# A mixture-of-experts kernel whose first expert's job is made 64 rows wide instead of 128

### What is the reference?

```python
D_MODEL, SEQ, D_FF, N_EXPERTS, TOP_K_EXPERTS = 1024, 256, 3584, 8, 2

def swiglu(h, w_gate, w_up, w_down):
    return (jax.nn.silu(h @ w_gate) * (h @ w_up)) @ w_down

def moe_swiglu(h, router, we_gate, we_up, we_down):
    logits = (h @ router).astype(F32)
    top_val, top_idx = lax.top_k(logits, TOP_K_EXPERTS)
    gates = jax.nn.softmax(top_val, axis=-1)
    dense_gate = jnp.sum(jax.nn.one_hot(top_idx, N_EXPERTS, dtype=F32) * gates[..., None], axis=-2)
    out = jnp.zeros_like(h)
    for e in range(N_EXPERTS):
        out = out + dense_gate[..., e:e + 1].astype(h.dtype) * swiglu(h, we_gate[e], we_up[e], we_down[e])
    return out

for layer in range(2):
    x = mixer_block(x, *mix_params[layer])
    h = rmsnorm(x, ffn_norms[layer])
    x = x + (swiglu(h, *ffn_params[0]) if layer == 0 else moe_swiglu(h, *ffn_params[1]))
return rmsnorm(x, final_norm)
```

### What does the change do?

Expert 0's first job becomes a narrow one. VectorE's ranking, picking, placing and job tables move from the wide pass into the narrow pass of job 0, and the small matrix `fold`, which a narrow pass needs, is made ahead of them. If expert 0 has more than 64 rows, rows 65 to 192 go to an additional wide job and rows 193 and up to an additional narrow one; for the other experts the thresholds stay as they are, and an additional pair still consists of one wide and one narrow job. The pass counters shift by one, since there is one wide pass fewer and one narrow pass more. ScalarE's main sequence is changed as VectorE's is.

```diff
                             if c == FF_CHUNKS - 1 and job is not None:
                                 gathered_high(job + 1, narrow_next=True)
 
-            def narrow_pass(n0, s0, pair, job):
-
-                done = pair * FF_CHUNKS
+            def narrow_pass(n0, s0, passes, job, narrow_next=False, ahead=0):
+
+                done = passes * FF_CHUNKS
                 for i in range(len(FFN)):
-                    split_hi(n0 + i, s0 + i, job=job)
-                    if i == 2:
+                    if i >= ahead:
+                        split_hi(n0 + i, s0 + i, job=job if has_last(job) else None)
+                    if has_last(job) and i == 2:
                         y_high(job)
                     for c in range(FF_CHUNKS):
                         if LAST_GATE[c] == i - 2:
...
                             act.wait_ge(pair_ready, done + (c + 1))
                             nc.scalar.activation(narrow_activations(c)[:, 0, :, :], narrow_act.rearrange("p (f n) -> p f n", f=4), ACT.Copy).then_inc(pair_hi_ready, 1)
                             if c == FF_CHUNKS - 1:
-                                gathered_high(job + 1, narrow_next=False)
+                                gathered_high(job + 1, narrow_next)
 
             def y_high(job):
 
...
                             y_low(job)
                         if i == 6:
                             add_scattered(job)
-                    if job is not None and not has_last(job):
-                        if i == 3:
-                            rank_experts()
-                        if i == 4:
-                            pick_jobs()
-                        if i == 6:
-                            place_jobs()
-                        if i == 8:
-                            job_table()
                     if job is not None:
                         if i == 9:
                             turn_slots(job)
...
                             if c == FF_CHUNKS - 1 and job is not None:
                                 gathered_low(job + 1, narrow_next=True)
 
-            def narrow_pass(n0, s0, pair, job):
-
-                done = pair * FF_CHUNKS
+            def narrow_pass(n0, s0, passes, job, narrow_next=False, ahead=0):
+
+                done = passes * FF_CHUNKS
                 for i in range(len(FFN)):
-                    split_lo(n0 + i, s0 + i, job=job)
-                    if i == 2:
-                        y_low(job)
-                    if i == 6:
-                        add_scattered(job)
+                    if i >= ahead:
+                        split_lo(n0 + i, s0 + i, job=job if has_last(job) else None)
+                    if has_last(job):
+                        if i == 2:
+                            y_low(job)
+                        if i == 6:
+                            add_scattered(job)
+                    else:
+                        if i == 3:
+                            make_fold()
+                            rank_experts()
+                        if i == 4:
+                            pick_jobs()
+                        if i == 6:
+                            place_jobs()
+                        if i == 8:
+                            job_table()
                     if i == 9:
                         turn_slots(job)
                     if i == 12:
-                        make_slots(job + 1, narrow_next=False)
+                        make_slots(job + 1, narrow_next)
                     for c in range(FF_CHUNKS):
                         if NARROW_TURN_AFTER[c] == i - 3:
                             dve.wait_ge(silu_t_ready, done + (c + 1))
...
                             dve.wait_ge(pair_hi_ready, done + (c + 1))
                             v.tensor_tensor(lo, narrow_act.rearrange("p (f n) -> p f n", f=4), hi, ALU.subtract).then_inc(pair_lo_ready, 1)
                             if c == FF_CHUNKS - 1:
-                                gathered_low(job + 1, narrow_next=False)
+                                gathered_low(job + 1, narrow_next)
 
             def gathered_low(job, narrow_next):
                 for b in range(2):
...
                 then(v.tensor_reduce(rank, above, AX.X, ALU.add))
                 then(v.tensor_scalar(mask_key, rank, EXPERTS - 1.5, None, ALU.is_lt))
                 then(v.scalar_tensor_tensor(narrow, rank, FIRST_PAIRS - 1.5, mask_key, ALU.is_gt, ALU.mult))
-                v.scalar_tensor_tensor(over_narrow, total, float(NARROW), narrow, ALU.is_gt, ALU.mult)
+                then(v.scalar_tensor_tensor(over_narrow, total, float(NARROW), narrow, ALU.is_gt, ALU.mult))
+                v.tensor_scalar(over_narrow[:, 0:1], total[:, 0:1], float(NARROW + P), None, ALU.is_gt)
                 then(v.tensor_scalar(over_wide, total, float(P), None, ALU.is_gt))
+                then(v.tensor_scalar(over_wide[:, 0:1], total[:, 0:1], float(NARROW), None, ALU.is_gt))
 
             def pick_jobs():
 
...
                 then(v.tensor_scalar(key, wide_rank, 2.0, EXPERTS - 1.0, ALU.mult, ALU.add))
                 v.tensor_tensor(extra_of, extra_of, over_narrow, ALU.mult)
                 then(v.tensor_tensor(key, key, over_wide, ALU.mult))
-                then(v.tensor_tensor(extra_of, extra_of, key, ALU.add))
-                for a, b, of in ((0, EXPERTS, job_of), (EXPERTS, JOB_COLUMNS, extra_of)):
-                    last = v.tensor_tensor(pick[:, a:b, :], of.unsqueeze(1).to_broadcast([P, b - a, EXPERTS]),
-                                           count_up[:, a:b].unsqueeze(2).to_broadcast([P, b - a, EXPERTS]), ALU.is_equal)
+                for a, step, of in ((0, 1, job_of), (EXPERTS, 2, key), (EXPERTS + 1, 2, extra_of)):
+                    b = EXPERTS if step == 1 else JOB_COLUMNS
+                    n = len(range(a, b, step))
+                    last = v.tensor_tensor(pick[:, a:b:step, :], of.unsqueeze(1).to_broadcast([P, n, EXPERTS]),
+                                           count_up[:, a:b:step].unsqueeze(2).to_broadcast([P, n, EXPERTS]), ALU.is_equal)
                 then(last)
 
             def place_jobs():
...
                     then(v.tensor_tensor(product, source.unsqueeze(2).to_broadcast([P, TT, JOB_COLUMNS, EXPERTS]), by_tile, ALU.mult))
                     then(v.tensor_reduce(table, product, AX.X, ALU.add))
                 extras = place[:, :, EXPERTS:].rearrange("p t (i s) -> p s t i", s=2)
-                v.tensor_scalar(extras[:, 0, :, :], extras[:, 0, :, :], -float(P), None, ALU.add)
-                then(v.tensor_scalar(extras[:, 1, :, :], extras[:, 1, :, :], -float(NARROW), None, ALU.add))
+                of_first = pick[:, EXPERTS:, 0].rearrange("p (i s) -> p s i", s=2)
+                for s, (offset, more) in enumerate(((-P, P - NARROW), (-NARROW, -P))):
+                    place_of = extras[:, s, :, :]
+                    then(v.scalar_tensor_tensor(place_of, of_first[:, s, :].unsqueeze(1).to_broadcast([P, TT, place_of.shape[2]]), float(more), place_of, ALU.mult, ALU.add))
+                    then(v.tensor_scalar(place_of, place_of, float(offset), None, ALU.add))
                 gates_in_parts(1, JOB_COLUMNS)
 
             def job_table():
...
                 then(v.tensor_tensor(jobs[:, N_PAIRS_AT:N_PAIRS_AT + 1], narrow_rank[:, EXPERTS - 1:], wide_rank[:, EXPERTS - 1:], ALU.max))
                 then(v.tensor_scalar(jobs[:, N_PAIRS_AT:N_PAIRS_AT + 1], jobs[:, N_PAIRS_AT:N_PAIRS_AT + 1], float(FIRST_PAIRS), None, ALU.add))
                 v.tensor_copy(jobs_i[:, :], jobs).then_inc(jobs_ready, 1)
+
+            def make_fold():
+
                 v.tensor_tensor(fold, identity[:, 0:NARROW], identity[:, NARROW:P], ALU.add).then_inc(fold_ready, 1)
 
             def gates_in_parts(a, b):
...
             gates_in_parts(0, 1)
             make_weight(0)
             split_lo(MOE_AT + 2, MOE_AT + 2)
-            gathered_low(0, narrow_next=False)
-            ffn_pass(MOE_AT, MOE_AT, 1, 1, job=0, ahead=SPLIT_SLOTS)
-            narrow_pass(MOE_AT + len(FFN), MOE_AT, 0, job=1)
+            gathered_low(0, narrow_next=True)
+            narrow_pass(MOE_AT, MOE_AT, 0, job=0, narrow_next=True, ahead=SPLIT_SLOTS)
+            narrow_pass(MOE_AT + len(FFN), MOE_AT, 1, job=1)
             dve.wait_ge(jobs_ready, 1)
             n_pairs = dve.value_load(jobs_i[0:1, N_PAIRS_AT:N_PAIRS_AT + 1], min_val=FIRST_PAIRS, max_val=MAX_PAIRS)
             with dve.Fori(1, n_pairs) as pair:
-                ffn_pass(2 * len(FFN) * pair + MOE_AT, MOE_AT, pair + 1, 1, job=2 * pair)
-                narrow_pass(2 * len(FFN) * pair + (MOE_AT + len(FFN)), MOE_AT, pair, job=2 * pair + 1)
+                ffn_pass(2 * len(FFN) * pair + MOE_AT, MOE_AT, pair, 1, job=2 * pair)
+                narrow_pass(2 * len(FFN) * pair + (MOE_AT + len(FFN)), MOE_AT, pair + 1, job=2 * pair + 1)
             n_jobs = 2 * n_pairs
             for half in range(2):
                 y = slice(half * BANK, (half + 1) * BANK)
...
                         if TRANSPOSE_AFTER[c2] == i:
```

(33 more changed lines are left out.)

### Where does the old version spend its time?

One profiled execution on the slowest core, in us unless ns is written; L12 is line 12 of the kernel. 1 busy time (PEld: TensorE's weight loads), 2 busy tenths in 40 slices (PEclk: granted clock), 3 DMA queues, 4 the chain that ended last, 5 costly groups with the idle time before them and its releaser, 6 DMA issues.

```text
span 1490.2 us, 18249 instructions
## 1 busy us (share of the span) xinstructions
PE 1382.8 (93%) x6851; PEld 1134.5 (76%) x6851; DVE 1146.2 (77%) x889; ACT 949.3 (64%) x768; POOL 25.9 (2%) x30
## 2 busy tenths in 40 slices
PE   6999999999999699989899998989998898999896
PEld 5887888888888578867678877768887677887674
DVE  4666554444556798889989898889888898989887
ACT  4454434333544467777877777877777886777775
POOL 0001000000000200000000000000000000000000
PEclk9999999999999799999999999999999999999999
DMA  9643655555543779999999999999999999999991
GB/s 364 215 135 127 216 180 197 178 190 173 175 168 113 261 266 334 372 377 373 363 389 384 331 378 361 362 388 379 339 368 373 358 382 389 358 339 378 368 364 45
DMA packets 186678, 440.08 MB, mean 295 GB/s; under 512 B 7136, under 2 KB 21472, under 8 KB 186336
## 3 DMA queue, kind: packets, MB, share of 16 engines
q1 hardware_dynamic: 185584, 435.75, 81.0%
q0 software_dynamic: 720, 2.62, 0.5%
q10 hardware_dynamic: 288, 0.52, 0.1%
HBM read 437.82 MB, written 1.05 MB: 294 GB/s over the span
## 4 chain that ended last, share of the span: by engine, by line
PE 75%; DVE 11%; issue 6%; ACT 6%; DMA 0%; POOL 0%; POOLq 0%; DVEq 0%; ACTq 0%
PE ps_all L1137 19%; PE ps_all L1139 19%; PE ps_all L1138 19%; DVE w_lo L677 8%; ACT w_hi L459 5%; PE ps_all L1433 5%; PE ps_all L1438 4%; PE ps_all L1420 3%; PE ps_all L1345 1%; PE ps_all L1472 1%; DVE rows_sb L688 1%; DMA gain<-in_l_mix_norm 0%; DVE act_even L914 0%; PE ps_all L1233 0%; PE ps_all L1232 0%
## 5 line engine op out<-in xcount | busy, mean ns | idle before, releaser
L677 DVE TENSOR_TENSOR w_lo<-raw,w_hi 128x2048 fp32r<-128x2048 f32 (+1 forms) x270 | 607.3, 2266 | 211.4 <-ACT w_hi L459 211.0
L459 ACT ACTIVATE w_hi<-raw 128x2048 fp32r<-128x2048 f32 (+1 forms) x270 | 509.0, 1894 | 220.0 <-PE ps_all L1139 192.7
L1137 PE MATMUL ps_all<-w_lo,h_hi 128*128 128x512 f32 (+2 forms) x960 | 374.8, 390 | 17.9 <-DVE w_lo L677 11.7
L1139 PE MATMUL ps_all<-w_hi,h_hi 128*128 128x512 f32 (+2 forms) x960 | 370.7, 386 | 0.0
L1138 PE MATMUL ps_all<-w_hi,h_lo 128*128 128x512 f32 (+2 forms) x960 | 370.3, 386 | 0.0
L677 DVE TENSOR_TENSOR w_lo<-masks,w_hi 128x2048 fp32r<-128x2048 f32 x96 | 218.5, 2290 | 35.4 <-ACT w_hi L459 35.3
L1137 PEld LDWEIGHTS ps_all<-w_lo,h_hi 128*128 128x128 f32 x960 | 181.0, 189 | 57.1 <-DVE w_lo L677 7.8
L459 ACT ACTIVATE w_hi<-masks 128x2048 fp32r<-128x2048 f32 x96 | 183.5, 1915 | 52.5 <-PE ps_all L1139 33.0
L1139 PEld LDWEIGHTS ps_all<-w_hi,h_hi 128*128 128x128 f32 x960 | 180.9, 188 | 33.7
L1138 PEld LDWEIGHTS ps_all<-w_hi,h_lo 128*128 128x128 f32 x960 | 181.2, 189 | 32.5
L1438 PE MATMUL ps_all<-w_lo,h_hi 128*128 128x512 f32 x448 | 183.7, 410 | 18.5 <-DVE w_lo L677 18.5
(11 more groups left out here) (222 smaller groups left out, 1203.2 us busy)
## 6 DMA issues: line engine op xcount, KB each, us to landing
raw<-in_l_we_gate SPq DMA_DIRECT2D x80, 1024.0 KB, 7.3
raw<-in_l_we_up SPq DMA_DIRECT2D x64, 1024.0 KB, 7.0
raw<-in_l_we_down SPq DMA_DIRECT2D x48, 1024.0 KB, 7.0
masks<-in_l_we_down SPq DMA_DIRECT2D x48, 1024.0 KB, 7.1
masks<-in_l_we_up SPq DMA_DIRECT2D x40, 1024.0 KB, 7.8
raw<-in_l_w_in SPq DMA_DIRECT2D x24, 912.0 KB, 4.9
late<-in_l_we_gate SPq DMA_DIRECT2D x16, 1024.0 KB, 7.2
late<-in_l_we_down SPq DMA_DIRECT2D x16, 1024.0 KB, 7.4
```

The lines of the kernel that those rows point to most:

```text
L459: nc.scalar.activation(slot(w_hi, s % SPLIT_SLOTS, cols), place[:, 0:cols], ACT.Copy).then_inc(hi_ready, 1)
L677: v.tensor_tensor(slot(w_lo, s % SPLIT_SLOTS, cols), raw_place(s, job)[0][:, 0:cols], slot(w_hi, s % SPLIT_SLOTS, cols), ALU.subtract).the ...
L1137: mm(dst, a_hi, b_lo, start=start, stop=False)
L1139: return mm(dst, a_hi, b_hi, start=False, stop=stop)
```

### What were the times without the change?

| | us |
|---|---|
| median of 3 runs | 1490.71 (1490.42 to 1494.94) |
| the profiled execution: own time | 1492.45 |
| the profiled execution: span of the trace | 1490.2 |
| PE busy (matmuls) | 1382.8 (93%) |
| VectorE busy | 1146.2 (77%) |
| ScalarE busy | 949.3 (64%) |

### Did it help?

The kernel needs nearly the same time, 0.3% more.

| | before | after |
|---|---|---|
| median of 14 runs each | 1492.58 us (1490.42 to 1495.32) | 1498.24 us (1493.46 to 1499.48) |
| span of the profiled execution | 1490.2 us | 1496.5 us |

The ratio is 1.003, with a 95% interval of 1.0019 to 1.004: the changed kernel is slightly slower. Expert 0 needed no additional job. The page of the changed kernel shows eight jobs still: 560 matmuls of each kind in the narrow gate and up units, 112 for each of five narrow jobs.

The account below looks back on a forecast made before the run. The prediction took the splitting chain on ScalarE and VectorE to bound a narrow job, TensorE a wide one. Job 0 gains 12.5 us, table work takes back 4.5: 8 us less, 1482.7 us, range 1473 to 1492, with eight jobs.

Parts of the forecast that it names:

- the other jobs stay as they are: Jobs 1 to 7: the prediction gave them no term in its sum, so no change in their time.
- The size of the gain in job 0: Job 0, wide to narrow: falls to the splitting chain's pace, 126 less 113.5 us, a gain of 12.5 us.
- The table work: Ranking and job tables on VectorE in the narrow job 0: estimated to take back 4.5 us of the gain.
- expert 0 would need an additional pair of jobs: Rival: expert 0 has more than 64 rows, adding a pair of jobs, 239.6 us, about 1722 us; chance 0.3.
- the table work would eat most of the gain: Smaller rival, job 0: table work holds the splitting chain for most of what is won, ending within 0.3%; no separate chance.
- the 0.31 for a slower kernel: Whole kernel: the chance the prediction gave to a slower outcome, beside faster 0.54 and same 0.15.

### Why was the prediction wrong?

The prediction was 8 us less, 1482.7 us: a narrow job 0 at a narrow job's pace saves 12.5 us, the job tables on VectorE take back 4.5, and the other seven jobs, which have no term in the sum, stay as they are. The measured outcome is 5.7 us more, 1498.24 us for 1492.58.

**The step that failed first: that the other jobs stay as they are.** The prediction put them at nothing without a reason. Their instructions are the same, but the code ahead of the loop that runs jobs 2 to 7 is 167 TensorE instructions shorter, so the loop starts at another place in the blocks of 16 KB in which TensorE's code is fetched. The loop's return then leads to a block that has only about 20 instructions left (an estimate from the nine matmuls and nine weight loads that run), and after these PE stands for 3.4 us, at each of the two returns. Behind the stall the slots for weights come free late, ScalarE waits 7.0 us and VectorE 6.0 us, and after the pause part of the matmuls run at 1.2 GHz in place of 2.4 (0.66 granted from 1000 to 1005 us). Jobs 3 to 6 grew from 480.8 to 489.1 us. This is the main cause, and it is shown: with 48 idle instructions (waits for what had long come) put ahead of TensorE's first matmul, which moves the loop's start past the border, the changed kernel took 1486.99 us, 11.3 us less, with no stall and 480.1 us for jobs 3 to 6; that is 9.0 of the 13.0 us by which the profiled span fell. With 12, which moves it nearer to the border, it took 1501.61 us, and the stall came six matmuls earlier and was 4.80 us long. With 256 the stalls were there as in the changed kernel, 3.4 us long. With the wide job 0 kept and only the code moved to the changed kernel's place, jobs 3 to 6 took 489.0 us.

The Trainium skill states, on the page "Runtime: NRT & Kernel Launch", under "Instruction fetch mechanics", that code is refilled in blocks of 256 instructions, 16 KiB, and that a taken branch breaks the sequential prefetch, so that the target's block, if it isn't in the window held, has to be fetched first. The trace agrees: the code packets are 16 KB each, and one comes at the return (992.1 us), within TensorE's branch (988.34 to 994.63 us). But that wait is not the main loss. The kernel before has it as well (6.42 us for 6.29), and it is mostly covered: VectorE's part of the weights was ready at 994.51 us, just before the branch ended, and only at the second return did PE wait for code at the target, for 1.24 us. Most of the loss is at the end of the target's block: the next packet starts 6.0 us after the first, at 998.1 us, and PE's nine matmuls were done at 997.25.

**The size of the gain in job 0.** The difference between a wide and a narrow job was taken as 126 less 113.5 us, from the starts at which ScalarE reads out a job's result. That is not the end of a job: the read-out began 1.9 us after the last matmul (1364.0 for 1362.1 us), except behind the last job (1477.5 for 1477.4). So the last job looked 1.8 us too short, and it was also the shortest of the narrow ones; both were taken off the narrow jobs and laid on the wide ones. By the ends of the matmuls the narrow jobs took 115.3 to 117.9 us and the wide ones of the loop 121.6 to 123.2: the difference is some 6 us. It could have been read from the same trace.

**The table work.** That it lies on a narrow job's path is borne out: with the ranking, the picking and the placing run twice, job 0 grew by 6.1 us in one run, in which the clock differed too. But a loss of 4.5 us by the move doesn't show. Where its clock did not fall at the end, the narrow job 0 took 117.6 to 118.2 us, little more than the other narrow jobs of the kernel before (115.3 to 117.9), and the wide job 0, which made the same tables, had taken 124.7, 1.5 to 3.1 us more than the other wide ones. By these lengths the move cost close to nothing. A reason may be that job 0 has no earlier job's result to split and add, which takes VectorE 3.7 us in another job (one instruction of 1.28 and two of 1.21 us); no run tests it. So two misses, a gain twice too large and a loss that was not there, cancelled for the most part, and that 8 us is near to what job 0 gave at the better clock is luck.

**What job 0 gave in the end:** 3.8 us in the profiled execution of the change, and 6.5, 7.0 and 7.1 us in those with 48, 12 and 256 instructions put in. What sets the first apart is TensorE's clock, which at the end of job 0 fell to 1.2 GHz for part of the time there and stayed at 2.4 GHz in the others; in all four PE had just waited 2.9 us for the activations of the last unit. The windows from 630 to 640 us, first of the change, then of the change with 48 instructions (busy us of PE, PEld, DVE, ACT and POOL, granted clock, DMA):

```profile
...
630.00:640.00 10.00, 7.12 (x19) 5.62 (x20) 6.78 (x6) 5.01 (x7) 0.00 (x0) 0.66 1.05 387
...
```

```profile
...
630.00:640.00 10.00, 6.26 (x28) 4.53 (x26) 7.94 (x7) 7.72 (x8) 0.00 (x0) 1.00 1.05 387
...
```

The prediction had no term for the clock at job 0's start either: from 530 to 540 us it was granted 0.83 in the change and 0.84 with 48 instructions put in, for 1.00 before. What that cost is not shown. The same window, first of the kernel before, then of the change:

```profile
...
530.00:540.00 10.00, 8.83 (x36) 6.46 (x36) 9.45 (x24) 6.21 (x5) 0.00 (x0) 1.00 0.83 285
...
```

```profile
...
530.00:540.00 10.00, 6.93 (x28) 5.73 (x29) 9.52 (x23) 3.37 (x2) 0.00 (x0) 0.83 0.83 280
...
```

With the stall gone the whole change is worth 0.32% (0.9968 of the kernel before, 0.9957 to 0.998), 4.9 us of 1491.91. So a narrow job 0 is indeed shorter than a wide one, and the 8 us were too many by about 3 for the whole kernel.

**The other risks.** That expert 0 would need an additional pair of jobs, at 1722 us, did not come about. Nearly all of the 0.31 for a slower kernel rested on it, so that the kernel did come out slower bears out nothing of the prediction. That the table work would eat most of the gain and leave the time within 0.3% is not what happened either, near as the ratio of 1.003 is: job 0 kept 3.8 us and more, and the loss came in jobs 3 to 6.

### What carries over to other kernels?

Read the trace at a loop's return before and after any change of code ahead of the loop: a wait with the releaser "issue" a few matmuls behind the jump is code arriving late, and some padding ahead of the loop decides whether it is there. Here a gain of 0.3% was lost to it, and moving the code alone made jobs 3 to 6 8.2 us longer, half a per cent of the kernel; so an edit should be judged with the loop's start at a good place in both kernels. Take a stage's length from the ends of the engine that bounds it, not from the start of the engine that reads its result.

### What did the runs show of the hardware?

A wait that is already met isn't free on TensorE: 256 instructions of two such waits each, ahead of the first matmul, delayed job 0 by 21.7 us, about 0.085 us for each instruction, and 48 of them delayed it by 0.5 us. At the loop's return two code packets for TensorE came about 6 us apart (6.1 us in the kernel before, 6.0 in the changed one, at the first return), and in the kernel before no stall of PE followed. Code had to come for ScalarE as well in the kernel before; its wait of 3.8 us went away with 14 instructions put ahead of its loop, and the kernel's time stayed the same. Why the granted clock fell at the end of the narrow job 0 in the execution of the change and not in those with padding is left open.
